# Context tiles in a stage of their own, and the gelu gate moved beside u and v, in an eight-core diffusion step

## The diff under test

The context mixer becomes a stage of its own before the latent first pass: both context tiles share each weight piece, and the forward and backward scans of one group of 128 channels run together, four at a time, without DRAM. After the latent first pass the second feed-forward of the two context tiles runs as a pair, with latent tile 7's convolution, gates and both scans as side work. gelu(gr) is computed in the second pass behind u and v and stays in SBUF (in ZB, G9). Weights of the second feed-forward are cast in that paired stage; those of the mixer are cast in the context stage, not ahead by copies between DRAM tensors. Positions in weave are now estimated microseconds.

```diff
-    GGS = dscr("GGS", [8, 128, 5120], BF16)
+    XB = dscr("XB", [2, 128, 4096], F32)
+    XM3 = dscr("XM3", [3, 128, 4096], BF16)
...
+        hoff = [cur[0], cur[0] + NJ * 1024]
+        H = [al("H%d" % i, [128, NJ, 512], BF16) for i in range(2)]
+        M2 = [al("M2%d" % i, [128, 8, 512], F32, at=hoff[i]) for i in range(2)]
+        VN = [al("VN%d" % i, [128, 4, D], BF16, at=hoff[i]) for i in range(2)]
+        UT = [al("UT%d" % i, [128, 512], F32, at=hoff[0] + 8192 + 2048 * i) for i in range(4)]
...
+        PF = Pool("F", {"TH": (8, 520, F32, o), "TI": (8, 520, F32, o + 16640), "BB": (3, 520, F32, o + 33280),
+                        "XC": (3, 520, F32, o + 39520), "XCB": (2, 528, BF16, o + 45760), "HF": (3, 512, F32, o + 39520)})
...
+        PC = Pool("C", {"TH": (4, 520, F32, soff), "TI": (4, 520, F32, soff + 8320), "BB": (4, 520, F32, soff + 16640),
+                        "XC": (4, 520, F32, x1), "XCB": (4, 528, BF16, x1 + 8320), "XR": (2, 520, F32, x0 + 8192),
+                        "WX": (1, 1024, BF16, x1 + 12544)})
...
-            def g_(c):
-                gg = GGs[c % 2]
-                act(gg[:], bank(banks[c]), AF.Gelu_apprx_tanh)
-                st("pool", GGS[c][:, 512 * p:512 * p + 512], gg[:], [("GG", c, p)])
...
+        def yr(c, jb, hf, g):
+            bb = jb["bb"][:, 0:512]
+            tt("dve", bb, bb, hf, ALU.add)
+            tt("dve", g[:, c, :], g[:, c, :], bb, ALU.mult)
...
+        def gr_steps(Ts, first):
+            held = {}
+
+            def step(T, c):
+                if c not in held:
+                    held[c] = held[c + 1] = held[c + 2] = held[c + 3] = piece("wg", c // 4, first)
+                w = held[c]
+                o = (c % 4) * 1024
+                b = nb()
+                hm = T["hm"]
+                mm(bank(b), [(w[:, o + kc * 128:o + (kc + 1) * 128], hm[:, kc, :]) for kc in range(8)], [w[:], hm[:]])
+                act(T["gg"][:, c, :], bank(b), AF.Gelu_apprx_tanh)
+            return [(1.75, lambda T=T, c=c: step(T, c)) for T in Ts for c in range(8)]
...
+        def c_front(c):
+            w, o = wx_slice(PC, c, True)
+            for T in (T8, T9):
+                conv(PC, T["t"], c, T["hm"], w, o, J)
+
+        def c_gates(c):
+            for d in range(2):
+                for T in (T8, T9):
+                    gate(PC, T["t"], c, d, J[(T["t"], c)], J)
...
+        def c_scan(c):
+            for j in jobs(c):
+                bx(j)
+            for t in (8, 9):
+                scan_f(t, c, J[(t, c, 0)])
+            for t in (8, 9):
+                scan_b(t, c, J[(t, c, 1)])
+
+        def c_yr(c):
+            for T in (T8, T9):
+                t = T["t"]
+                yr(c, J[(t, c, 1)], J[(t, c, 0)]["bb"][:, 0:512], T["gg"])
...
+        sides = [(0, n9), (15, lambda: c_front(0)), (26, lambda: c_gates(0)), (30, lambda: c_ix(0))]
+        for c in range(8):
+            t0 = 34 + 22 * c
+            sides += [(t0, lambda c=c: c_e1(c)), (t0 + 3.5, lambda c=c: c_e2(c)), (t0 + 9, lambda c=c: c_scan(c)),
+                      (t0 + 17, lambda c=c: c_yr(c))]
+            if c < 7:
+                sides += [(t0 + 3, lambda c=c: c_front(c + 1)), (t0 + 13, lambda c=c: c_gates(c + 1)),
+                          (t0 + 18, lambda c=c: c_ix(c + 1))]
+        sides += [(100, lambda: mod_group(5)), (165, lambda: mod_group(6)), (215, lambda: mod_group(7))]
+        Ts = [T8, T9]
+        main = gr_steps(Ts, True) + v_steps(Ts, True) + u_steps(Ts, True) + f_steps(1, Ts, True)
+        weave(main, sides)
+        ld_xa(8, XG[1])
+        main = f_steps(2, Ts, True) + out_steps(Ts, True)
+        sides = [(56.5, lambda: ld_xa(9, XG[0])), (56.6, lambda: ld("sp", tk8(XM), XM3[2], [("XM3", 2)]))]
+        sides += [(72, lambda: st("pool", XB[0], tk8(XG[1]), [("XB", 0)]))]
...
+        for A in range(8):
             xg = XG[A % 2]
             xo = XG[1 - A % 2]
-            sides = []
-            main = ff_gu(1, [(XM, H0)], False) + ff_d(1, [(A, xg, H0)], False)
-            if s == 1:
-                ps = [(8, XG[0], HM, RS[1]), (9, XG[1], YG, RS[2])]
+            p = A - 1
+            main = ff_gu(1, [(XM, H[0])], False) + ff_d(1, [(A, xg, H[0])], False)
+            if A == 0:
+                sides = norm_sides(8, 2, XG[1], RS[0], HM, 0.1, 0.2, 4, 6, 1.2) + norm_sides(9, 2, XG[0], RS[1], ZB, 4.1, 4.2, 8, 16, 1.2)
...
+                def fconv(p, c, held):
+                    if c % 4 == 0:
+                        slot = held["w"] = WR[wcnt[0] % NW]
+                        wcnt[0] += 1
+                        ld("sp", slot[:], WSCR["wx"][c // 4], wx_keys(c // 4))
+                    conv(PF, p, c, HM, held["w"], (c % 4) * 1024, J)
...
+                for c in range(8):
+                    t0 = 19 + 5.6 * c
+                    sides += [(t0, lambda p=p, c=c, held=held: fconv(p, c, held)),
+                              (t0 + 7.9, lambda p=p, c=c: gate(PF, p, c, 0, J[(p, c)], J)),
+                              (t0 + 12.9, lambda p=p, c=c: ix(J[(p, c, 0)])),
+                              (77 + 4.5 * c, lambda p=p, c=c: fe1(p, c)), (82.5 + 4.5 * c, lambda p=p, c=c: fscan(p, c))]
+            if A < 7:
+                sides += n1_sides(A + 1, xo, 30)
...
+        main = (ff_gu(2, [(XM, H[0]), (YG, H[1])], True) + ff_d(2, [(8, XG[0], H[0]), (9, XG[1], H[1])], True)
+                + v_steps([T7], False) + u_steps([T7], False) + f_steps(1, [T7], False) + f_steps(2, [T7], False)
+                + out_steps([T7], False) + v_steps([T6], False) + u_steps([T6], False) + gr_steps([T6], False))
...
+        def d_scan(c):
+            jf, jb = J[(7, c, 0)], J[(7, c, 1)]
+            bx(jf)
+            bx(jb)
+            scan_f(7, c, jf)
+            scan_b(7, c, jb)
+            cp("dve", HFL[:, c:c + 1], jf["bb"][:, 0:1])
+            yr(c, jb, jf["bb"][:, 1:513], ZB)
+        for c in range(8):
+            t0 = 36 + 22 * c
+            sides += [(t0, lambda c=c: d_front(c)), (t0 + 7, lambda c=c: d_gates(c)), (t0 + 10, lambda c=c: d_each(c, ix)),
+                      (t0 + 12, lambda c=c: d_each(c, lambda j: ex1(PD, j))), (t0 + 13, lambda c=c: d_e2(c)), (t0 + 17, lambda c=c: d_scan(c))]
...
+        for A in range(7, -1, -1):
+            xg = Ts[A]["xg"]
+            main = ff_gu(2, [(XM, H[0])], False) + ff_d(2, [(A, xg, H[0])], False)
+            sides = final_sides(A, xg, RS[0], 100, 114, 118, 121, 2.4)
+            if A >= 1:
+                B = A - 1
+                T = Ts[B]
+                main += f_steps(1, [T], False) + f_steps(2, [T], False) + out_steps([T], False)
                 for c in range(8):
-                    sides.append((33 + off + 0.8 * c if off == 0 else 41 + 0.9 * c, gg[c]))
-                off += 8
+                    t0 = 6 + 8.3 * c
+                    sides += [(t0 - 10, lambda B=B, c=c: b_ldxc(B, c)), (t0, lambda B=B, c=c: b_gate(B, c)),
+                              (t0 + 7.5, lambda B=B, c=c: ix(J[(B, c, 1)])),
+                              (74 + 4.5 * c, lambda B=B, c=c: b_ldhf(B, c)),
+                              (77 + 4.5 * c, lambda B=B, c=c: b_e1(B, c)), (82.5 + 4.5 * c, lambda B=B, c=c: b_scan(B, c))]
+                sides.append((40, lambda B=B, T=T: ld_xa(B, T["xg"])))
+                sides += norm_sides(B, 2, T["xg"], RS[1], XM, 178, 186, 190, 193, 2.2)
+                if A >= 2:
+                    C = A - 2
+                    sides.append((170.5, lambda C=C: ld_hm(C)))
+                    main += v_steps([Ts[C]], False) + u_steps([Ts[C]], False) + gr_steps([Ts[C]], False)
```

More of the change, by code:

```diff
@@ L298, in build_nc @@
         YG = al("YG", [128, 8, 512], BF16)
[L299 to L303, removed]
+        ZB = al("ZB", [128, 8, 512], BF16)
+        SQ = al("SQ", [128, 8, 512], BF16)
         NW = 4
         WR = [al("WR%d" % i, [128, 4096], BF16) for i in range(NW)]
-        thoff = cur[0]
@@ L307, in build_nc @@
[L307 to L325, removed]
+        off = lambda t: INFO[t[:].name][0]
+        hoff = [cur[0], cur[0] + NJ * 1024]
@@ L326, in build_nc @@
+        XGT = al("XGT", [128, 8, 512], F32, at=soff)
+        RS = [al("RS%d" % i, [128, 512], F32) for i in range(2)]
+        NTMP = 4
         TMP = [al("TMP%d" % i, [128, 512], F32) for i in range(NTMP)]
-        BD = al("BD", [128, 2, 8, 128], BF16)
+        BD = al("BD", [128, 2, 2, 8, 128], BF16)
         GVB = al("GVB", [128, D], F32)
@@ L483, in win, with wx_keys, wx_slice, conv @@
                 return 0, 511, 1
[L484 to L492, removed]
+            return 512 * p - 1, 512, 0
+        def wx_keys(i):
+            return [("W", "wx", i, q) for q in range(4)]
+        def wx_slice(pl, c, first):
+            sl = pl.get("WX")
+            i, q = c // 4, c % 4
+            src = slice(q * 1024, (q + 1) * 1024)
+            if first:
+                ld("pool", sl[:], WSRC["wx"][i][:, src])
+                st("sp", WSCR["wx"][i][:, src], sl[:], [("W", "wx", i, q)])
+            else:
```

(263 more changed lines are left out.)

442 lines of the change are left out of this document (121 added, 321 removed).

## What the kernel has to compute

```python
def rg_lru(x, h0, w_r, b_r, w_i, b_i, lam, reverse):
    ...
    r = jax.nn.sigmoid(jnp.einsum('bthi,hij->bthj', xh, w_r).reshape(B, T, D_RNN) + b_r)
    i = jax.nn.sigmoid(jnp.einsum('bthi,hij->bthj', xh, w_i).reshape(B, T, D_RNN) + b_i)
    log_a = (LRU_C * r.astype(jnp.float32)) * jax.nn.log_sigmoid(lam.astype(jnp.float32))
    ...
    a_cum, b_cum = lax.associative_scan(_lru_combine, (a, bx), reverse=reverse, axis=1)

def mixer(h, h0_f, h0_b, p):
    z = h @ p['w_in']  # (B, T, IN_COLS)
    xr, gr, u, v, ga, gb = jnp.split(z, IN_SPLITS, axis=-1)
    xr = centred_dwconv(xr, p['conv_w'], p['conv_b'])
    hf = rg_lru(xr, h0_f, p['w_r'][0], p['b_r'][0], p['w_i'][0], p['b_i'][0], p['lam'][0], False)
    hb = rg_lru(xr, h0_b, p['w_r'][1], p['b_r'][1], p['w_i'][1], p['b_i'][1], p['lam'][1], True)
    y_rnn = jax.nn.gelu(gr) * (hf + hb)
    y_g = chunk_gmlp(jax.nn.gelu(u), jax.nn.gelu(v), p['gmlp_norm'], p['w_s'], p['b_s'])
    merged = jax.nn.sigmoid(ga) * (y_rnn @ p['w_br']) + jax.nn.sigmoid(gb) * (y_g @ p['w_bg'])
    return merged @ p['w_out'], hf[:, -1], hb[:, 0]

def trunk_layer(x, cond, h0_f, h0_b, p):
    ...
    x = x + 0.5 * g1 * swiglu(modulate(x, p['norm1'], sh1, sc1), p['ff1_gate'], p['ff1_up'], p['ff1_down'])
    y, hf, hb = mixer(modulate(x, p['norm2'], sh2, sc2), h0_f, h0_b, p)
    x = x + g2 * y
    x = x + 0.5 * g3 * swiglu(modulate(x, p['norm3'], sh3, sc3), p['ff2_gate'], p['ff2_up'], p['ff2_down'])
```

## Baseline

| what | value |
|---|---|
| time, median of 3 runs | 4639.34 us (4635.34 to 4650.94) |
| profiled execution, time | 4655.74 us |
| profiled execution, span of the slowest core | 4654.2 us |
| TensorE (PE) busy | 3919.5 us, 84%, 17952 matmuls |
| VectorE (DVE) busy | 1889.3 us, 41% |
| ScalarE (ACT) busy | 1721.1 us, 37% |
| GpSimd (POOL) busy | 339.9 us, 7% |
| mean granted TensorE clock by core | 0.913 to 0.923 |

### Its profile

How to read it: one execution, slowest core, us unless ns; L and a number is a source line. 1 busy time by engine, 2 the same in 40 slices (tenths; PEclk the granted TensorE clock), 3 DMA queues, 4 the chain that set the end, 5 groups by cost and what they waited for, 6 DMA issues and landing times.

```text
span 4654.2 us, 51763 instructions; the slowest of 8 cores (4600.8 to 4654.2 us)
## 1 busy us (share of the span) xinstructions
PE 3919.5 (84%) x17952; PEld 1730.3 (37%) x17952; DVE 1889.3 (41%) x3004; ACT 1721.1 (37%) x2625; POOL 339.9 (7%) x638
## 2 busy tenths in 40 slices
PE   3993566877878889886499999999999999999987
PEld 1441122333333334332144343434343434343433
DVE  1222532434435445344535353535353434444441
ACT  2222432434334344344443343434343434333331
POOL 0000001001010110001100000000000000000000
PEclk7996788989889999888699999999999999999999
DMA  7886357577666665353345464646464646464543
GB/s 160 188 180 138 129 157 206 163 202 202 190 194 197 197 202 194 145 195 123 106 150 197 159 208 148 204 153 201 156 201 157 201 161 203 155 203 155 193 155 106
DMA packets 128338, 807.03 MB, mean 173 GB/s; under 512 B 18703, under 2 KB 18863, under 8 KB 65202
## 3 DMA queue, kind: packets, MB, share of 16 engines
q1 hardware_dynamic: 82658, 572.69, 35.7%
q0 software_dynamic: 45424, 231.03, 19.9%
HBM read 750.92 MB, written 158.37 MB: 195 GB/s over the span
## 4 chain that ended last, share of the span: by engine, by line
PE 61%; DMA 15%; DVE 10%; ACT 8%; issue 5%; POOL 1%; DVEq 0%; ACTq 0%; SPq 0%; POOLq 0%
PE PS L253 60%; DMA WR<-s_gu 4%; DMA WR<-w_mod 3%; DMA GGS<-GGl 3%; DMA HFS<-BB 2%; DVE XC L280 2%; ACT TMP L266 2%; DVE TMP L280 1%; DVE BB L570 1%; ACT SQ L266 1%; DMA WR<-s_wo 1%; ACT L266 1%; DVE VN L280 1%; DVE BB L280 1%; DVE H L270 1%
## 5 line engine op out<-in xcount | busy, mean ns | idle before, releaser
L253 PE MATMUL PS<-XM,WR 128*128 128x512 bf16 x7456 | 1743.9, 394 | 203.2 <-DMA WR<-s_gu 70.3
L253 PEld LDWEIGHTS PS<-XM,WR 128*128 128x128 bf16 x7456 | 747.8, 101 | 1158.5 <-issue 366.8
L270 DVE TENSOR_TENSOR H<-TMP,PS 128x512 bf16<-128x512 f32 x440 | 301.5, 687 | 1297.3 <-PE PS L253 879.5
L253 PE MATMUL PS<-HM,WR 128*128 128x512 bf16 x2880 | 710.2, 396 | 96.0 <-DMA WR<-w_wx 39.1
L253 PE MATMUL PS<-H,WR 128*128 128x512 bf16 x3520 | 773.5, 383 | 2.8 <-DMA WR<-w_wd 2.8
L266 ACT ACTIVATE TMP<-PS 128x512 f32<-128x512 f32 x680 | 400.9, 593 | 974.3 <-PE PS L253 970.2
L253 PEld LDWEIGHTS PS<-H,WR 128*128 128x128 bf16 x3520 | 346.7, 99 | 425.6 <-issue 32.6
L253 PEld LDWEIGHTS PS<-HM,WR 128*128 128x128 bf16 x2880 | 288.6, 101 | 455.4 <-issue 160.5
L280 DVE SCALAR_TENSOR_TENSOR XG<-PS,GH,XG 128x512 f32<-128x512 f32 x240 | 179.7, 749 | 365.2 <-PE PS L253 365.2
L253 PE MATMUL PS<-YG,WR 128*128 128x512 bf16 x1184 | 277.3, 382 | 3.7 <-DVE YG L270 1.7
L266 ACT ACTIVATE BB<-BB,ONEC 128x512 f32<-128x512 f32 (+1 forms) x160 | 115.5, 722 | 386.9 <-DVE BB L280 383.4
(11 more groups left out here) (114 smaller groups left out, 2623.7 us busy)
## 6 DMA issues: line engine op xcount, KB each, us to landing
WR<-s_gu SPq DMA_DIRECT2D x198, 1024.0 KB, 5.2
WR<-s_wd SPq DMA_DIRECT2D x144, 704.0 KB, 4.8
WR<-s_f SPq DMA_DIRECT2D x80, 1024.0 KB, 5.6
XG<-xin SPq DMA_DIRECT2D x10, 2048.0 KB, 14.8
XA<-XG POOLq DMA_DIRECT2D x10, 2048.0 KB, 9.2
XG<-XA SPq DMA_DIRECT2D x10, 2048.0 KB, 9.5
WR<-s_wv SPq DMA_DIRECT2D x20, 1024.0 KB, 12.6
WR<-s_wu SPq DMA_DIRECT2D x20, 1024.0 KB, 5.5
```

The lines of the kernel that those rows point to most:

```text
L253: ins = e.matmul(out, lhsT=l, rhs=rh, start=(start and i == 0), stop=(stop and i == n - 1))
L270: P.add(eng, lambda e: e.tensor_tensor(out=out, in0=in0, in1=in1, op=op), ks(in0, in1), ks(out))
```

## Expected

TensorE was taken to bound the second half, not the first. Its 3890 us of matmuls plus 70 (start), 90 (context stage), 20 (its entry), 90 (first pass) and 70 (second pass and stage between) gave 4230 us, range 4090 to 4430.

## On the chip

Change in run time: +1.5%.

The changed kernel took 4706.63 and 4721.04 us, 1.0149 times the kernel before (95% interval 1.01 to 1.0197): 1.5% slower, where 4230 us was forecast. All times and ratios here leave out the runs in which the cores of a die had a lower granted clock, two of four for the changed kernel. The profiled execution took 4706.63 us.

What follows compares the result with a forecast made beforehand.

Steps and rivals of the forecast that it cites:

- the term for the first pass: Latent first pass: 90 us beyond the matmul floor, over the whole pass.
- the one for the second pass with the stage before it: Second pass and the stage between the passes: 70 us beyond the matmul floor.
- the case against it: Context scans serialize for 250 us, first pass keeps 188 us per tile for want of a free buffer: near 4680 us; slower 0.05.
- The 115 us that ScalarE had waited for the gate's stores: Kernel before, 350 to 2320 us: ScalarE idle 115 us because the stored gelu gate must leave its two small buffers.
- the three waits of TensorE that it named: Between 350 and 2320 us, causes of slack: 110 us on modulation weights, 70 on feed-forward weights, 64 on XCB.
- 110 with its entry in my sum: Context stage: 90 us beyond the matmul floor, plus 20 at its entry; a serial run of scan groups ends it.
- at the start (70 forecast: Start of the kernel: 70 us beyond the matmul floor.
- a floor, 17952 matmuls at 0.217 us: Whole kernel: all matmuls on TensorE would take 3890 us, hardly moved since the change keeps the arithmetic.
- 0.273 us per matmul from 1500 to 1650 us: Kernel before, first half: TensorE busy 129 of 150 us with 550 matmuls, read as not bound by TensorE.

## Looking back

### Why the prediction was wrong

**The main cause.** The changed kernel is 1.5% slower, where 9% faster was forecast, because buffers of its new pools wait for their neighbours. The pools place buffers 2080, 1056 and 2048 bytes apart from starts that are no multiple of 128, while the program derives its waits from 128-byte pieces of SBUF. With the waits alone derived from 16-byte pieces, all work and addresses as they were, the changed kernel took 4344.63 us for 4706.63, which is 0.938 of the kernel before and inside the range that was forecast; the same edit in the kernel before gave a ratio of 1.0007.

**The step that failed** is the term for the first pass (90 us beyond the matmuls, eight steps together) and the one for the second pass with the stage before it (70 us). Measured were 378 and 244 us. The prediction gives no working for either term, and it has none at all for waits between neighbouring buffers: its only word on buffers is of their number, in the case against it. With the false waits gone the two terms are 189 and 109 us. So the false waits are two thirds of what the first term missed and three quarters of what the second missed; the rest was put too low for other reasons, and 189 is still twice 90.

**What it did in the first pass.** The gates of one channel group wait for the convolved copy of the next group, and TensorE, which takes its work in the program's order, stands still: 106.8 us in this pass, up to 4.9 us at a time. With only the convolution buffers tracked finely the kernel took 4558.52 us, and a first-pass step 166.0 us on average for 185.0. With only the scan buffers and the reloaded states tracked finely the step took 171.9 us, so the scan buffers held it up as well.

**What it did in the second pass.** The reload of one forward state holds up the use of the one before, and even instructions that read no state; VectorE falls behind, the final norm's squares come late, and TensorE waits up to 19.7 us for them, 113.4 us from the end of the first pass on. With only the scan buffers and reloaded states tracked finely these waits were 26.2 us, a second-pass step took 249.2 us on average for 262.8, and the kernel 4534.02 us.

**What was right.** That the time beyond the matmuls was to be had, and by these means: without the false waits the change is worth 6.2%. The 115 us that ScalarE had waited for the gate's stores vanished with the stores. Of the three waits of TensorE that it named, the one for feed-forward weights fell from 70.3 to 2.7 us over the span (17.0 without the false waits) and the one for modulation weights from 123.8 to 43.0, though the prediction says that their loads stay. The third, for the bf16 copy of the convolved x, rose from 93 to 172 us by the false waits and is 29 us without them.

**The strongest counter-case was half right.** It put the other side near 4680 us, by a first pass that keeps its 188 us per tile and context scans that serialize for 250 us. The step did stay, at 182 to 189 us, "for want of a free buffer" as it said, though a free one was there; that the time came out near 4680 is in part luck. The context stage did cost more than forecast: it takes 518 us with 184 beyond its matmuls, against 110 with its entry in my sum, and 483 us with 149 beyond them once the false waits are gone. Not all of that is scans: in the 518 us, 35.5 are waits for the weights of u and of the convolution. I had held this case for 5 in 100, because I weighed it by its parts and not by how little of the slack had a shown cause.

**What stays of the forecast.** Between 4345 and 4230 us lie 115. By the same count without the false waits, the time beyond the matmuls is 1 us at the start (70 forecast; the count takes the small modulation matmuls there at full price), 149 in the context stage (110), 189 in the first pass (90) and 109 in the rest (70). In the context stage TensorE still waits for ScalarE and VectorE, which run four scans of a group in a row: 30.2 us for the scratch tiles TMP, 17.8 us for the last gated state. The first pass keeps 48.1 us of waits for the squares of its norms and 22.5 for the mixer's normed input at the seams of its steps. The gate matmuls that left had not covered the squares: the kernel before waited 48.5 us for them in its last six steps. Whether these waits would shrink with other positions of the side work was not tried.

**Where the prediction hid it.** The sum went from a floor, 17952 matmuls at 0.217 us, upward by terms that no row carried. The floor held: TensorE was busy for the same work, 3924 us for 3920. The time beyond it was put at 340 us and measured 809, and for new buffers no row of the kernel before can show it. What could be read ahead is the source: 520 float32 columns are 2080 bytes, which is no multiple of the 128-byte pieces. One reading also flattered the case: 0.273 us per matmul from 1500 to 1650 us divides the whole stretch by its 550 matmuls, where 0.217 divides busy time only; by busy time it was 0.234.

### What to carry to other kernels

When a program derives its waits itself from pieces of memory, a buffer's spacing is part of its schedule: track finer than any gap between buffers, which is what was measured here, or round every start and size up to the tracker's piece, which was not tried here but is how the kernel before was laid out. An instruction that is released by a tile it neither reads nor overwrites is the sign to look for in a trace. And a single shortened step can mislead: of the two partial cures, the one meant for the second pass saved as much per step in the first.

### What the runs showed of the hardware

The granted clock was not only at its two levels, 1.2 and 2.4 GHz. In the kernel after it was 0.81 over two first-pass steps that do the same work as those around them, with TensorE busy 166.6 and 161.1 us, and they took hardly longer, 189.1 and 182.7 us for 182.2 in the step behind them. So TensorE's speed did not set their length. Its shorter waits for the convolved copy shrank instead: at 0.81 they were 0.58 to 0.91 us, in the two steps behind (0.92 and 0.91) mostly 1.33 to 1.79 us:

```profile
1355.60:1544.70 189.10, 166.60 (x621) 68.06 (x633) 86.00 (x135) 80.04 (x118) 9.76 (x19) 0.81 0.43 153
1544.70:1727.40 182.70, 161.10 (x600) 65.80 (x611) 85.81 (x135) 76.97 (x115) 9.73 (x19) 0.81 0.44 156
1727.40:1909.60 182.20, 143.98 (x617) 62.49 (x627) 86.16 (x135) 78.34 (x116) 9.73 (x19) 0.92 0.46 161
```

That 0.81 is a level and no mean of the two others shows in the profile's records of the clock, which hold 0.8125 for up to 88.7 us on end, in a short stretch in which TensorE was busy throughout, and in the time of the same 172 matmuls in a step with 0.81 and in the one that ended at 1909.6 us:

```profile
1484.00:1492.00 8.00, 8.00 (x32) 3.26 (x30) 2.67 (x4) 2.67 (x4) 0.00 (x0) 0.81 0.29 91
```

```profile
1480.19 46.38 PE L254 MATMUL PS<-H,WR 128*128 128x512 bf16 x172
...
1845.49 38.15 PE L254 MATMUL PS<-H,WR 128*128 128x512 bf16 x172
```

What brought it on, no run here shows.

The waits cost twice: in a first-pass step of about 625 weight loads, TensorE was busy 147.4 us at a mean granted clock of 0.90 with the false waits, and 138.5 us at 0.97 without them.

ScalarE loads its function tables more often after the change, 157 times for 107, at 1283 ns each, 201.4 us for 137.3. The Trainium skill, in "ScalarE activation tables: per-element evaluation and per-set limits", section "What a function is on this engine", gives the same 1283 ns between functions of different sets. The kernel without the false waits makes 157 loads too and is faster than the one before, so they are not what made the changed kernel slower.
